# A mixture-of-experts trunk: gathering tokens for two expert pairs at once, in fp32r instead of bf16

## The edit

x is split into two fp32r parts instead of three bf16 ones: ScalarE rounds x to the first, GpSimd subtracts once for the second. The one-hot is in fp32r and covers four experts (256 columns), and each gather product serves two pairs. A pair's place in the stream of TensorE still has two halves, each now of two chunks of x for both of the next two pairs: the pairs of even number gather chunks 0 to 3, those of odd number chunks 4 to 7. The gathered tokens alternate between the space of x transposed and that of x. The one-hots weighted by the gates get two buffers, and the loops of ScalarE and VectorE are unrolled by four pairs, as those of TensorE were.

```diff
@@ -231,13 +232,16 @@
 
         class E:
             v = Carve()
-            parts = v(3, TC, D, dt=BF16)
-            rest_b_at = v.at
-            rest_b = v(TC, D)
-            rest_a = v(TC, D)
-            norm = rest_a
+            x_hi_at = v.at
+            v(TC, D)
+            ye_at = v.at
+            v(4, FF)
             one_of_slot_at = v.at
             v(TC, P)
+            oh_at = v.at
+            v(TC, QUAD, SLOTS)
+            x_lo_at = v.at
+            norm = v(TC, D)
             sc = v(TC, EXPERTS)
             sel = v(TC, EXPERTS)
             above = v(TC * GROUPS, PER_GROUP, PER_GROUP)
...
-            posm_all = v(TC, MAX_ROUNDS * EXPERTS + 2)
-            gate_all = v(TC, MAX_ROUNDS * EXPERTS + 2)
-            oh = v(TC, 2, SLOTS, dt=BF16)
-            ohg = v(TC, 2, SLOTS)
+            posm_all = v(TC, MAX_ROUNDS * EXPERTS + 3 * QUAD)
+            gate_all = v(TC, MAX_ROUNDS * EXPERTS + 3 * QUAD)
+            ohg = v(2, TC, 2, SLOTS)
-            xg = v(DC, 2 * SLOTS)
...
+        E.x_hi, E.x_lo = (rounded(name, TC * D, arena_at + 4 * at)[:, :].rearrange("p (t d) -> p t d", t=TC)
+                          for name, at in (("x_hi", E.x_hi_at), ("x_lo", E.x_lo_at)))
+        E.oh = rounded("one_hot", TC * QUAD * SLOTS, arena_at + 4 * E.oh_at)[:, :].rearrange(
+            "p (t e s) -> p t e s", t=TC, e=QUAD)
+        E.xg = (xT[:, :, :], x_tok[:, :, :].rearrange("p t d -> p (t d)").rearrange("p (k s) -> p k s", k=DC))
...
                 s = f"moe{layer}_"
 
                 for t in range(TC):
-                    pool.wait_ge(sem("x_part0"), layer * TC + t + 1)
-                    nc.gpsimd.tensor_tensor(E.rest_a[:, t], x_tok[:, t], E.parts[:, 0, t], ALU.subtract
-                                            ).then_inc(sem("x_rest"), 1)
-                    pool.wait_ge(sem("x_part1"), layer * TC + t + 1)
-                    nc.gpsimd.tensor_tensor(E.rest_b[:, t], E.rest_a[:, t], E.parts[:, 1, t], ALU.subtract
-                                            ).then_inc(sem("x_rest"), 1)
-
-                def gates_of(g):
+                    pool.wait_ge(sem("x_hi"), layer * TC + t + 1)
+                    nc.gpsimd.tensor_tensor(E.x_lo[:, t], x_tok[:, t], E.x_hi[:, t].bitcast(F32), ALU.subtract
+                                            ).then_inc(sem("x_lo"), 1)
+
+                def gates_of(g, side):
 
                     pool.wait_ge(sem(s + "oh"), g + 1)
                     nc.gpsimd.tensor_tensor(
-                        E.ohg, E.oh, E.gate_all[:, :, bass.ds(g * 2, 2)].unsqueeze(3).broadcast_to([P, TC, 2, SLOTS]),
+                        E.ohg[:, side], E.oh[:, :, 2 * side:2 * side + 2].bitcast(F32),
+                        E.gate_all[:, :, bass.ds(g * 2, 2)].unsqueeze(3).broadcast_to([P, TC, 2, SLOTS]),
                         ALU.mult).then_inc(sem(s + "ohg"), 1)
 
                 pool.wait_ge(sem("gates_ready"), (layer + 1) * MAX_ROUNDS)
-                gates_of(0)
+                for side in range(2):
+                    gates_of(side, side)
                 pool.wait_ge(sem(f"moe{layer}_rounds"), 1)
                 extra = extra_pairs(pool, layer)
-                with pool.Fori(1, extra + PAIRS) as g:
-
-                    pool.wait_ge(sem(s + "gates_turned"), g)
-                    gates_of(g)
+                with pool.Fori(2, extra + PAIRS, 2) as first:
+
+                    for side in range(2):
+                        pool.wait_ge(sem(s + "gates_turned"), first + (side - 1))
+                        gates_of(first + side, side)
 
             moe(0)
 
...
 
                 def leading_part(t):
                     act.wait_ge(sem("ln_done"), 2 * layer * LN_STEPS + 2 * t + 2)
-                    nc.scalar.copy(E.parts[:, 0, t], x_tok[:, t]).then_inc(sem("x_part0"), 1)
-
-                def middle_part(t):
-                    act.wait_ge(sem("x_rest"), 2 * (layer * TC + t) + 1)
-                    nc.scalar.copy(E.parts[:, 1, t], E.rest_a[:, t]).then_inc(sem("x_part1"), 1)
-
-                def last_part(t):
-                    act.wait_ge(sem("x_rest"), 2 * (layer * TC + t) + 2)
-                    nc.scalar.copy(E.parts[:, 2, t], E.rest_b[:, t]).then_inc(sem("x_part2"), 1)
+                    nc.scalar.copy(E.x_hi[:, t], x_tok[:, t]).then_inc(sem("x_hi"), 1)
 
                 rstd_root(2 * layer, 0)
                 leading_part(0)
                 rstd_root(2 * layer, 1)
                 turned_x(2 * layer, 0)
-                middle_part(0)
                 turned_x(2 * layer, 1)
                 leading_part(1)
                 act.wait_ge(sem("logits"), layer + 1)
                 nc.scalar.activation(E.scT[0:EXPERTS], bank[LOGITS_BANK[layer]][0:EXPERTS, 0:S], ACT.Sigmoid
                                      ).then_inc(sem("scores_T"), 1)
-                last_part(0)
-                middle_part(1)
-                last_part(1)
-
-                def gathered(count):
-
-                    act.wait_ge(sem(s + "gathered"), count * 2)
-                    nc.scalar.copy(E.xg[:, 4:8], bank[7][:, :].rearrange("p (k s) -> p k s", k=4)
+
+                def gathered(count, to, ks, b):
+
+                    act.wait_ge(sem(s + "gathered"), count)
+                    nc.scalar.copy(E.xg[to][:, ks], bank[b][:, :].rearrange("p (k s) -> p k s", k=2)
                                    ).then_inc(sem(s + "xg_by_act"), 1)
 
-                gathered(1)
+                gathered(2, 0, slice(2, 4), 5)
+                gathered(4, 0, slice(6, 8), 7)
                 act.wait_ge(sem(f"moe{layer}_rounds"), 1)
                 extra = extra_pairs(act, layer)
-                with act.Fori(0, extra + PAIRS) as g:
+
+                def expert_pair(g, c):
                     act.wait_ge(sem(s + "used"), g * PAIR_UNITS + DC)
                     nc.scalar.activation(E.h, bank[4][:, :], ACT.Silu).then_inc(sem(s + "silu"), 1)
                     act.wait_ge(sem(s + "h_turned"), g + 1)
                     nc.scalar.copy(E.hT, bank[4][:, :].rearrange("p (k s) -> p k s", k=FC)
                                    ).then_inc(sem(s + "hT"), 1)
-                    gathered(g + 2)
+                    at = 4 * (c % 2)
+                    gathered(g * 2 + 6, (c // 2 + 1) % 2, slice(at + 2, at + 4), 7)
                     act.wait_ge(sem(s + "gates"), g * 2 + 2)
                     act.wait_ge(sem(s + "used"), g * PAIR_UNITS + PAIR_UNITS)
                     nc.scalar.activation(E.ye_half, bank[4][:, :], ACT.Copy, scale=E.gate_of_slot
                                          ).then_inc(sem(s + "ye_half"), 1)
+
+                with act.Fori(0, extra + PAIRS, PAIRS_PER_TURN) as first:
+                    for c in range(PAIRS_PER_TURN):
+                        expert_pair(first + c, c)
 
                 own.did(nc.scalar.activation(act_stats[:, 5:6], eps[:, :], ACT.Sqrt))
                 act.wait_ge(sem(s + "added"), TC)
...
                 own.settle()
                 own.did(V.tensor_reduce(E.den, E.gate, AX.X, ALU.add))
 
-                def one_hot(g):
+                def one_hot(g, side):
 
                     V.tensor_tensor(
-                        E.oh, slot_no[:, :].unsqueeze(1).unsqueeze(1).broadcast_to([P, TC, 2, SLOTS]),
+                        E.oh[:, :, 2 * side:2 * side + 2], slot_no[:, :].unsqueeze(1).unsqueeze(1).broadcast_to([P, TC, 2, SLOTS]),
                         E.posm_all[:, :, bass.ds(g * 2, 2)].unsqueeze(3).broadcast_to([P, TC, 2, SLOTS]),
                         ALU.is_equal).then_inc(sem(s + "oh"), 1)
 
-                def gathered(count):
-
-                    dve.wait_ge(sem(s + "gathered"), count * 2 - 1)
-                    V.tensor_copy(E.xg[:, 0:4], bank[6][:, :].rearrange("p (k s) -> p k s", k=4)
+                def gathered(count, to, ks, b):
+
+                    dve.wait_ge(sem(s + "gathered"), count)
+                    V.tensor_copy(E.xg[to][:, ks], bank[b][:, :].rearrange("p (k s) -> p k s", k=2)
                                   ).then_inc(sem(s + "xg_by_dve"), 1)
 
 
...
 
                 places_in_round(0)
                 own.settle()
-                one_hot(0)
+                for side in range(2):
+                    one_hot(side, side)
                 for r in range(1, MAX_ROUNDS):
                     places_in_round(r)
                 own.did(V.tensor_reduce(E.most, bank[7][:, 64:64 + EXPERTS], AX.X, ALU.max))
...
                 for r in range(MAX_ROUNDS):
                     V.tensor_copy(E.gate_all[:, :, r * EXPERTS:(r + 1) * EXPERTS], E.gate
                                   ).then_inc(sem("gates_ready"), 1)
-                gathered(1)
+                gathered(1, 0, slice(0, 2), 4)
+                gathered(3, 0, slice(4, 6), 6)
                 dve.wait_ge(sem(f"moe{layer}_rounds"), 1)
                 extra = extra_pairs(dve, layer)
                 own.did(V.memset(E.one_of_slot.bitcast(F32), 0.0))
-                dve.wait_ge(sem("x_part2"), (layer + 1) * TC)
```

(79 more changed lines are left out.)

## The computation

```python
def grouped_moe(x, router_w, router_b, w_gate, w_up, w_down):
    scores = jax.nn.sigmoid((x @ router_w).astype(jnp.float32))
    ...
    gate = jnp.einsum('bsk,bske->bse', w, jax.nn.one_hot(expert_ids, N_EXPERTS, dtype=jnp.float32)).astype(x.dtype)
    y = jnp.zeros_like(x)
    for e in range(N_EXPERTS):
        h = jax.nn.silu(x @ w_gate[e]) * (x @ w_up[e])
        y = y + gate[..., e:e + 1] * (h @ w_down[e])
    return y

# after the mixer and after the experts of each layer:
x = layer_norm(DN_ALPHA * x + y, ln_g[i, n], ln_b[i, n])
```

## Baseline

| what | value |
| --- | --- |
| median of 3 runs | 796.69 us (795.63 to 798.48) |
| the profiled execution: its own time, its span | 799.16 us, 797.4 us |
| TensorE matmul busy | 761.8 us, 96% of the span |
| VectorE, ScalarE, GpSimd busy | 314.4, 215.4, 67.5 us |
| share of the chain that ended last: TensorE, VectorE, DMA | 87%, 7%, 1% |
| lines 1582 and 1612 (expert products) in that chain | 28%, 14% |
| line 1542 (the gather) in that chain | 6% |
| line 914, two steps for the second half of the tokens, in layer 0 and in layer 1 | 1.41 us, 3.29 us |
| DMA from 720 to 740 us | 422 GB/s, the 16 engines busy throughout |
| DMA from 770 to 780 us | 270 GB/s, a share of 0.65 |

### One profiled run, no edit

How to read it: one execution, slowest core, us unless ns; L and a number is a source line. 1 busy time by engine, 2 the same in 40 slices (tenths; PEclk the granted TensorE clock), 3 DMA queues, 4 the chain that set the end, 5 groups by cost and what they waited for, 6 DMA issues and landing times.

```text
span 797.4 us, 11626 instructions
## 1 busy us (share of the span) xinstructions
PE 761.8 (96%) x4524; PEld 451.0 (57%) x4524; DVE 314.4 (39%) x639; ACT 215.4 (27%) x361; POOL 67.5 (8%) x99
## 2 busy tenths in 40 slices
PE   6999999999999999999999999979899999999994
PEld 2768454444344434469999997757444344434441
DVE  1426163211121112168775578876511121112114
ACT  0324041101110111065553665331401110111013
POOL 3130031000000000041221000001200000000000
PEclk9999999999999999999999999999999999999998
DMA  8955553999999999994331433049699999999991
GB/s 329 415 225 242 194 229 153 423 420 421 420 421 422 421 421 422 422 417 150 115 117 55 162 126 136 1 178 386 249 423 420 421 420 421 422 422 421 422 398 53
DMA packets 35593, 245.91 MB, mean 308 GB/s; under 512 B 4320, under 2 KB 5088, under 8 KB 7008
## 3 DMA queue, kind: packets, MB, share of 16 engines
q1 hardware_dynamic: 35552, 245.36, 75.7%
HBM read 244.29 MB, written 1.05 MB: 308 GB/s over the span
## 4 chain that ended last, share of the span: by engine, by line
PE 87%; DVE 7%; ACT 2%; issue 1%; DMA 1%; SPq 1%; DVEq 0%; ACTq 0%
PE bank L1582 28%; PE bank L1612 14%; PE bank L1542 6%; PE bank L1560 4%; PE bank L1415 3%; PE bank L1640 3%; PE bank L1641 3%; PE bank L1642 3%; PE bank L1403 2%; PE bank L1780 2%; PE bank L1781 2%; PE bank L1782 2%; PE bank L1429 1%; PE bank L1359 1%; DMA ring<-in_mla_in 1%
## 5 line engine op out<-in xcount | busy, mean ns | idle before, releaser
L1582 PE MATMUL bank<-ring,arena 128*64 128x512 f32 x768 | 168.4, 594 | 0.6 <-issue 0.6
L1582 PEld LDWEIGHTS bank<-ring,arena 128*64 128x64 f32 x768 | 54.4, 137 | 107.4 <-issue 104.4
L1144 DVE TENSOR_TENSOR arena<-arena,bank 128x512 f32<-128x512 f32 x16 | 11.0, 687 | 216.3 <-ACT arena L742 216.3
L1612 PE MATMUL bank<-ring,arena 128*64 128x512 f32 x384 | 85.0, 595 | 0.0
L1642 PE MATMUL bank<-xT_r,w_lo 128*128 128x256 f32 x248 | 70.6, 285 | 0.0
L742 ACT ACTIVATE arena<-bank 128x512 f32<-128x512 f32 x16 | 9.6, 598 | 206.9 <-PE bank L1582 206.9
L1542 PE MATMUL bank<-arena 128*128 128x128 bf16 x864 | 55.9, 221 | 2.1 <-DVE arena L1089 2.1
L1582 PE MATMUL bank<-arena 128*64 128x512 f32 x256 | 56.5, 594 | 0.0
L1612 PEld LDWEIGHTS bank<-ring,arena 128*64 128x64 f32 x384 | 26.5, 137 | 49.2 <-issue 48.0
L1542 PEld LDWEIGHTS bank<-arena 128*128 128x128 bf16 x864 | 52.9, 99 | 2.6 <-issue 2.2
L1640 PE MATMUL bank<-xT_r,w_hi 128*128 128x256 f32 x168 | 49.7, 296 | 0.0
(11 more groups left out here) (299 smaller groups left out, 1172.1 us busy)
## 6 DMA issues: line engine op xcount, KB each, us to landing
ring<-in_moe SPq DMA_DIRECT2D x144, 1024.0 KB, 15.8
arena<-in_moe SPq DMA_DIRECT2D x48, 1024.0 KB, 18.4
ring<-in_mlstm SPq DMA_DIRECT2D x24, 1024.0 KB, 4.8
ring<-in_mla_o SPq DMA_DIRECT2D x1, 4096.0 KB, 24.7
ln_gb<-in_ln SPq DMA_DIRECT2D x4, 1024.0 KB, 10.2
ring<-in_mla_ukv SPq DMA_DIRECT2D x1, 2048.0 KB, 15.5
ring<-in_mla_in SPq DMA_DIRECT2D x3, 576.0 KB, 8.5
ring<-in_mla_uq SPq DMA_DIRECT2D x1, 1536.0 KB, 11.1
```

The source lines that it names most:

```text
L1582: last = mm(bank[4 + m][side[e], :], E.xg[:, k, side[e]], w[:, m, e], start=(k == 0), stop=(k == DC - 1), skip_group_check=True)
L1612: last = mm(bank[5 - half][side[e], :], E.hT[:, f, side[e]], w[:, ff, e], start=(f == 0), stop=(f == FC - 1), skip_group_check=True)
```

## A guess before measuring

TensorE was taken to pace the expert stages, the DMA queue close behind. Savings of 10.6 us (gather), 1.9 us (second layer norm) and 0.8 us (routers) sum to 13.3 us: 783.4 us predicted, range 779.5 to 788.

## Measured

New time over old: 0.9921, so faster.

| | before | after |
| --- | --- | --- |
| median of 7 runs | 796.69 us (795.63 to 801.87) | 791.58 us (789.31 to 792.82) |
| ratio after to before | | 0.9921 (95%: 0.9905 to 0.9937) |
| profiled execution: its own time, its span | 799.16, 797.4 us | 789.47, 787.7 us |
| mean granted clock of the profiled execution | 0.989 | 0.994 |

The change makes the kernel 0.8% faster: by the ratio about 6.3 us (5.0 to 7.6), where 13.3 us were forecast. The two medians of the table are 5.1 us apart, those of a later session 6.3 us (797.40 and 791.13 us). The median after lies above the forecast range.

The account below looks back on a forecast made before the run.

Parts of the forecast that it names:

- the weights' queue: Expert stages: last unit of weights landed about 6.5 us before TensorE wanted it, so saving 5.3 us per layer just fits.
- The price of the new gather in a pair: Expert stages: gather halves take 2.16 us against 2.82 us, 0.66 us less per pair, 10.6 us over 16 pairs.
- Silu, product, gates and the copy of h transposed: Expert pairs: the vector work that the gather halves cover should still fit, by about 0.2 us.
- The routers' term: Ahead of the experts: about 1.9 us at the second layer norm plus 0.8 us net in all elsewhere.
- the layer norm step: Ahead of the second expert stage: no remainder of x formed on GpSimd meanwhile, giving about 1.9 us.
- the small step in each router: Both routers: another collision ends, worth about 0.75 us on TensorE.
- the first gather is a little shorter: Both layers: with the ended collision and the second one-hot, part of 0.4 us net gain per layer.
- the second one-hot: Both routers: takes back 0.43 us of the gain there.

## Review

### Why the prediction was wrong

**The cause that decided it: the weights' queue.** The forecast was that a saving of 5.3 us per layer just fits under the transfers, since the last unit landed about 6.5 us before TensorE wanted it. This step failed. The slack was read from when the queue ran dry, at the last unit of the stage. The last four units of the stage serve the last down product; the tight ones are the four before them, the second half of the last gate and up products. TensorE takes eight units in 13.9 us in the first half of a pair, 1.74 us each, while the queue, at 421 to 422 GB/s, brings one in 2.5 us. In the second layer before, the eighth unit of the last pair landed at 768.6 us and was needed at 771.5 us, so the slack was 2.9 us, and seven faster pairs used 5.5 us. TensorE now waits for the last four units of the gate and up products, and the last pair of each layer takes 30.4 and 30.5 us instead of 28.25 and 28.26 us: 4.4 us lost in two pairs, where 1.3 us were forecast as gain. With the refills of layer 1 cut to half their bytes, the changed kernel took 787.5 us against 791.1 us, and the last pair of that layer 27.45 us; the kernel before did not change by the same cut (797.7 against 797.4 us). So it is the rate of the queue, and it binds only since the change. That is 5.7 us less than forecast, the larger part of the shortfall.

By the Trainium skill, "DMA: Bandwidth & Descriptors", section "Where 436 GB/s comes from", the ports into SBUF end at 435 GB/s. The 421 to 422 GB/s that these traces hold for 200 us are within 4% of that. The same section puts the HBM side of such transfers at about 358 GB/s; the traces have more, and the measurement decides.

**The price of the new gather in a pair was right.** Forecast: 2.16 us instead of 2.82 us. Measured: 2.15 us, with the matmuls 0.12 us apart as in the mLSTM stage before, although a weight load lasts 0.19 us. A pair gained 0.81 us rather than 0.66 us; of the rest most lies at the transposes next to the gather, as the gather starts 0.13 us behind the first two instead of 0.22 us, and 0.36 us behind the four of h instead of 0.44 us. The seven pairs ahead of the last gave 5.8 us in layer 0, of which 0.3 us is low clock in the first pair before (14.22 us for products that take 13.95 us), and 5.5 us in layer 1. So fourteen pairs gave 11.0 us against 9.3 us forecast for them. Silu, product, gates and the copy of h transposed stayed covered, as forecast.

**The routers' term failed too, by about 2.7 us.** Forecast: 1.9 us at the second layer norm and 0.8 us net elsewhere. The vector steps themselves did as forecast: the layer norm step went from 3.29 us to 1.42 us, and the small step in each router from 1.68 us to 0.19 us. The small step of the first router before, with the subtraction that it met, and below it both steps of the kernel after (its lines 1073 and 916 are lines 1071 and 914 of before):

```profile
118.81 2.20 POOL L578 TENSOR_TENSOR arena<-arena 128x1024 f32<-128x1024 f32 x1 [1.81 <-ACT arena L711]
...
119.37 1.68 DVE L1071 SCALAR_TENSOR_TENSOR arena<-arena 128x32 f32<-128x32 f32 x1
```

```profile
119.42 0.19 DVE L1073 SCALAR_TENSOR_TENSOR arena<-arena 128x32 f32<-128x32 f32 x1
...
550.62 1.42 DVE L916 SCALAR_TENSOR_TENSOR x_tok<-arena,rstd,ln_gb 128x512 f32<-128x512 f32 x2
```

But "the first gather is a little shorter" was wrong. In layer 1 the first gather took 573.19 - 570.38 = 2.8 us before and takes 566.70 - 562.71 = 4.0 us after: 32 matmuls at 0.12 us instead of 48 at 0.058 us, for two pairs, before any product can start. In layer 0 it had taken 4.18 us before, but at the low level of the clock; only against that figure is 4.0 us a little shorter. Before, in both layers, and after, in layer 1:

```profile
123.88 4.18 PE L1542 MATMUL bank<-arena 128*128 128x128 bf16 x48 [1.05 <-DVE arena L1089]
...
570.38 2.88 PE L1542 MATMUL bank<-arena 128*128 128x128 bf16 x48 [1.05 <-DVE arena L1089]
```

```profile
562.71 0.47 PE L1555 MATMUL bank<-one_hot,x_hi 128*128 128x256 f32 x2 [1.39 <-DVE one_hot L1091]
...
566.70 13.95 PE L1598 MATMUL bank<-ring,xT 128*64 128x512 f32 x64
```

At the full clock the first router is 0.7 us longer than before (14.9 against 14.2 us from the second turn of x to the first product; the 14.2 us are from the kernel before with the refills of layer 1 halved, whose first router ran at the full clock) and the second 0.7 us shorter (20.25 against 20.95 us): nothing in sum. By parts, TensorE gained 1.5 us at the layer norm step and 0.7 us per router at the small step, and lost 0.3 us per router to the second one-hot and 1.1 to 1.2 us per router to the gather. The gather is nearly the whole of the 2.7 us.

**The sum.** Forecast: 9.3 (fourteen pairs) + 1.3 (two last pairs) + 2.7 (routers) = 13.3 us. From the traces: 11.0 - 4.4 + 0.0 = 6.6 us: 5.7 us less by the last pairs, 2.7 us less by the routers, 1.7 us more by the other pairs. It lies within the 5.0 to 7.6 us of the ratio, and near the 7 us between executions of the same clock.

**What the removed work on GpSimd was worth.** With the second remainder and the two bf16 roundings put back and unread, the changed kernel took 796.1 us, 4.9 us more, and stood at 0.9973 (0.9956 to 0.9991) of the kernel before. So about three quarters of the 6.3 us hang on this work being gone, although the routers as a whole gained nothing: what it gave back there, the longer first gather took. About 1.7 us of the 4.9 us is the layer norm step (3.15 against 1.42 us). Most of the rest is clock, as far as its one profile shows. Each of the three profiles with that work (the kernel before, the same with halved refills, and this one) shows the granted clock near 0.5 of full, 1.2 GHz, inside at least one router; in the three without it, it stays at 1.00, 2.4 GHz, in both. Ahead of the fall in the second router TensorE had stood 1.3 to 1.4 us for the layer norm step, but in the profile of the kernel before the same stand was followed by no fall there. So the link between this work and the fall rests on six profiles; why an execution shows it in one router, in the other or in both, and whether the stand brings it on at all, is not shown. By the Trainium skill, "GPSIMD Engine Reference", section "1. Specifications", GpSimd and VectorE share their interfaces to SBUF, and VectorE instructions with two inputs in SBUF contend. The trace agrees: the small step, which has two SBUF inputs, took 1.68 us beside the subtraction and 0.19 us without it.

### What to carry to other kernels

When two engines run close to each other, ask for the slack at each transfer, not at the last one: take the time at which the tightest piece landed (issue plus time to landing) and the time at which its consumer began, in the burst where the consumer is fastest. A saving beyond that slack comes back as waits. And before a duration is taken from a row, look at the granted clock of that stretch, and at the other layer's row for the same work: a first gather of 4.18 us at the low clock was one of 2.8 us at the full clock.

### What the runs showed of the hardware

- fp32r matmuls of 256 columns start 0.12 us apart in short groups of eight between fp32 transposes too, and they followed fp32 transposes no later than the bf16 matmuls of before did (0.13 us behind them against 0.22 us).
- Near the end of a stage a transfer of 1 MB landed 26.8 us after its issue, with the DMA engines busy throughout; at half the bytes it was about 5 us.
- A step of 32 elements on VectorE, started while GpSimd subtracted 1024 elements, ended only with that subtraction (119.37 + 1.68 against 118.81 + 2.20 us) and took 1.68 us instead of 0.19 us.
- Where TensorE's granted clock fell to 1.2 GHz inside the second router, that stretch took 24.4 and 24.5 us, against 20.3 to 21.0 us in the four profiles where it did not fall there.
